# Expert weights in 8 KB rows, and the token gather with its operands exchanged

## The chip, the cores and the metric

The kernel runs on one core of a Trainium2 chip. The metric is device time in microseconds of one execution; what is compared is the median of several executions. In the profile the engines are PE (TensorE; PEld is its weight load), DVE (VectorE), ACT (ScalarE), POOL (GpSimd) and SP (SyncE, which here issues nearly all transfers). "DMA" is the sixteen engines that carry the transfers.

## The reference, cut to what matters

The program is two layers over 256 tokens of width 1024: a mixer (convolution and attention in the first layer, retention in the second), then a mixture of 32 experts, each followed by a layer norm. All arrays are float32. The change lies in the mixture:

```python
def hier_moe(h, rg_w, rg_b, re_w, re_b, w_gate, w_up, w_down):
    ...                                   # each token gets two of 32 experts, with weights
    combine = jnp.einsum('tk,tke->te', w, jax.nn.one_hot(ids, N_EXPERTS, dtype=jnp.float32))
    def expert_step(acc, params):
        wg, wu, wd, cw = params           # 1024x256, 1024x256, 256x1024, one column of combine
        y = (jax.nn.silu(hf @ wg) * (hf @ wu)) @ wd
        return acc + cw[:, None] * y.astype(jnp.float32), None
    acc, _ = lax.scan(expert_step, jnp.zeros(hf.shape, jnp.float32), (w_gate, w_up, w_down, combine.T))
```

Here `h = x * (1 + scale) + shift` (the modulation, one factor and one term per column), and the result goes with x into a layer norm. The expert weights are 3 MB an expert, 100.7 MB a layer; every expert is loaded once in each layer.

## The kernel before

**Routing.** After the mixer's layer norm, `turn_x` transposes x and `router` computes the scores, the two experts of each token and its rank in each expert's list. Each expert has 32 slots; a quad is four experts, so 128 slots, and a layer has eight quads. `select` (DVE, L1710) makes a 0/1 matrix `sel` of 256 tokens by 128 slots for a quad, and `weight` (L1719) the same with the routing weights.

**One quad on PE.** `gather` (L1093) makes the chosen rows of x, transposed: for each of eight column sets k and two token tiles, the x tile is the loaded weight (128x128, its elements 8 apart in memory, since x is read as `(p k)`), and `sel` moves through it. The result lies turned as the experts want it, and ACT modulates it on its way out of PSUM in eight instructions of 128 columns (`gathered`, L810). Then gate and up (L1141): 64 matmuls each, four experts side by side in 32 columns of the array. silu (ACT, L818), product (DVE, L1736), four transposes (L1156, L1158), an eviction (DVE, L1738), the down projection (L1167), the gate of the residual (DVE, L1730), and `scatter` (L1103), which adds the weighted rows back to the tokens. On PE the gather of quad q+1 stands between gate/up and the transposes of quad q; the scatter of quad q stands in quad q+1 behind the first gate or up half.

**The loads.** A layer's weights are 48 chunks of 2 MB, six a quad: two of gate, two of up, two of down. A gate or up chunk holds half of the contraction rows of all four experts; in HBM a partition's rows of one expert lie together, 8 KB, and a chunk takes 4 KB of them. A down chunk holds one of the two row blocks (in the last quad of a layer one column half, 2 KB rows). Chunk 0 lies in spare buffers; the others go through nine places in turn, so chunk n can be loaded when chunk n-9 is used (`chunk_used`, which PE raises after each chunk; SP waits for it at L576's `load_chunk`). One place is split over two buffers with three and one experts, two places are split in halves. SP issues the chunks in order, ahead of need as far as the places allow: in the first layer from chunk 4 on while the mixer ends, in the second chunks 1 to 9 during the retention.

**Order of engines.** Each engine's program is written by hand and in order; semaphores join them. The lines and the names touched are in the functions below.

Of the kernel before, what the change touches and what calls it, by code (L numbers as in the profile page):

```python
# [164 lines left out]
def build(nc, a, out):  # L165
    ctx = ExitStack()
    with ctx:
# [181 lines left out]
        gdiff_ready = sem("gdiff_ready")  # L349
        ediff_ready = sem("ediff_ready")  # L350
# [11 lines left out]
        gath_sb = sem("gath_sb")  # L362
# [97 lines left out]
        def pieces(l, n):  # L460

            if n == 0 or l == 0 and n < PIECED:
                return PER_QUAD
            return 2 if PLACE_ORDER[l][(n - 1) % PLACES] in (SPLIT_PLACE,) + MIXED else 1
# [18 lines left out]
        y_sb = M[:, 1024:2048]  # L483
        turn = [M[:, 2048 + HALF * b:2048 + HALF * (b + 1)] for b in range(2)]
# [38 lines left out]
        wd_k = a["moe_w_down"].rearrange("l e (k p) n -> k (l e) p n", k=KF)  # L523
# [12 lines left out]
        def _(sp):  # L536
# [18 lines left out]
            def load_piece(l, n, e):  # L555

                assert n < (PIECED, 1)[l]
                dst, ld, _ = chunk(l, n)
                src = (wg_d, wu_d)[n // 2][EXPERTS * l + e, :, D * (n % 2):D * (n % 2 + 1)]
                sp.dma_start(dst[e], src).then_inc(ld, 16)  # L560

            def chunk_src(l, n):
                i, r = n // CHUNKS, n % CHUNKS
                four = slice(EXPERTS * l + PER_QUAD * i, EXPERTS * l + PER_QUAD * (i + 1))
                if r < 4:
                    return (wg_d, wu_d)[r // 2][four, :, D * (r % 2):D * (r % 2 + 1)]
                if i < QUADS - 1:
                    return wd_k[r - 4][four]
                rows = slice(KF * four.start, KF * four.stop)
                return wd_d[rows, :, HALF * (r - 4):HALF * (r - 3)]  # L570

            def load_run(at, l, n, e, count):

                ld, src = chunk(l, n)[1], chunk_src(l, n)
                rows = src.shape[0] // PER_QUAD
                sp.dma_start(at.rearrange("p (e n) -> p e n", e=rows * count),  # L576
                             src[rows * e:rows * (e + count)].rearrange("e p n -> p e n")).then_inc(ld, 16)
# [180 lines left out]
            sp.wait_ge(x_ready, 5)  # L758
# [15 lines left out]
        def _(act):  # L774
# [23 lines left out]
            def router(l):  # L798

                act.wait_ge(gdiff_ready, l + 1)  # L800
                act.activation(d4, d4, ACT.Exp).then_inc(exp_ready, 1)
                act.wait_ge(ediff_ready, l + 1)
                act.activation(e_x, e_d, ACT.Exp).then_inc(exp_ready, 1)

            def gathered(l, q):

                for k in range(KD):
                    if k % 4 == 0:
                        act.wait_ge(gath_ps, 2 * q + k // 4 + 1)
                    ins = act.activation(xselT[:, k, :], PS[:, GATH[k // 4], P * (k % 4):P * (k % 4) + P], ACT.Identity,  # L810
                                         bias=mod_c[:, 2 * l + 1, 0, k:k + 1], scale=mod_c[:, 2 * l + 1, 1, k:k + 1])
                    if k % 4 == 3:
                        ins.then_inc(gath_sb, 1)
# [200 lines left out]
        def _(pe):  # L1014
# [70 lines left out]
            def gather(q, b):  # L1085
# [4 lines left out]
                for k in range(KD):  # L1090
                    o = PS[:, GATH[k // 4], P * (k % 4):P * (k % 4) + P]
                    for t in range(TT):
                        ins = pe.matmul(o, xk[:, t, k, :], sel[b][:, t].rearrange("p e s -> p (e s)"), start=(t == 0), stop=(t == TT - 1))  # L1093
                    if k % 4 == 3:
                        ins.then_inc(gath_ps, 1)
# [18 lines left out]
            def quad(l, i):  # L1114
# [18 lines left out]
                for u in range(2):  # L1133
                    for half in range(2):
                        if u == 0:
                            pe.wait_ge(gath_sb, 2 * q + half + 1)
                        w = use_chunk(l, CHUNKS * i + 2 * u + half)
                        for kk in range(KD // 2):
                            k = KD // 2 * half + kk
                            for e in range(PER_QUAD):  # L1140
                                ins = pe.matmul(PS[SLOTS * e:SLOTS * (e + 1), GU, FE * u:FE * (u + 1)],  # L1141
                                                xselT[:, k, SLOTS * e:SLOTS * (e + 1)], w[e][:, FE * kk:FE * (kk + 1)],
                                                start=(k == 0), stop=(k == KD - 1))
# [11 lines left out]
                for k in range(KF):  # L1155
                    pe.transpose(PS[:, TURN, P * k:P * (k + 1)], act_sb[:, P * k:P * (k + 1)], ident)  # L1156
# [3 lines left out]
                ins.then_inc(turn_ps, 1)  # L1160

                pe.wait_ge(turn_sb, q + 1)
                if i + 1 < QUADS:
                    pe.wait_ge(gath_sb, 2 * (q + 2))
                def down(w, k, h, at):
                    for e in range(PER_QUAD):
                        ins = pe.matmul(PS[SLOTS * e:SLOTS * (e + 1), DOWN[h], :],  # L1167
                                        turn[b][:, P * k + SLOTS * e:P * k + SLOTS * (e + 1)],
                                        w[e][:, HALF * at:HALF * (at + 1)], start=(k == 0), stop=(k == KF - 1))
                    return ins  # L1170

                if i < QUADS - 1:
                    for k in range(KF):
                        w = use_chunk(l, CHUNKS * i + 4 + k)
                        ins = down(w, k, 0, 0)
                        if k == KF - 1:
                            ins.then_inc(down_ps, 1)
                        down(w, k, 1, 1).then_inc(chunk_used, 1)
                else:
                    for h in range(2):  # L1180
                        w = use_chunk(l, CHUNKS * i + 4 + h)
                        down(w, 0, h, 0)
                        down(w, 1, h, 1).then_inc(chunk_used, 1)
                        scatter(q, b, h)

            def experts(l):
                gather(QUADS * l, 0)
                for i in range(QUADS):
# [330 lines left out]
        def _(dve):  # L1519
# [115 lines left out]
            def router(l):  # L1635
# [13 lines left out]
                for t in range(TT):  # L1649
                    ch.step(dve.max_index(mi[:, t, :], mx[:, t, :], g_pad[:, t, :]))  # L1650
                dve.tensor_tensor(d4, g_pad[:, :, 0:GROUPS], mx[:, :, 0:1].broadcast_to((P, TT, GROUPS)), ALU.subtract)\
                   .then_inc(gdiff_ready, 1)
# [15 lines left out]
                dve.tensor_tensor(e_d, mx[:, :, 1:2], mx[:, :, 0:1], ALU.subtract).then_inc(ediff_ready, 1)  # L1668
# [466 lines left out]
```

## Time and profile before

| | us |
|---|---|
| median of 3 runs | 875.01 (874.31 to 875.65) |
| the profiled execution | 877.33 |
| its span in the trace | 875.5 |
| mixture, layer 0: first gather to the end of the last scatter | 172.58 to 398.35 |
| mixture, layer 1: the same | 643.56 to 865.47 |
| PE busy, DVE, ACT, POOL | 86%, 43%, 24%, 13% of the span |
| DMA: 307.75 MB | 351 GB/s over the span |

The table's last rows are shares over the whole span and hide that the stages differ: the rows at the end of this part come from views of single stretches. A chain entry such as "211.31 7.82 PE PS L1093 x32" is start, length, engine, and how many instructions; each float32 matmul of the program shows as two instruction records in the trace (a transpose as one), so a gather of 16 matmuls is 32 records.

### The profile page before, as it was taken

What the parts mean: (1) busy time and instruction counts of PE and PEld (TensorE: products, weight loads), DVE (VectorE), ACT (ScalarE), POOL (GpSimd) and SP (SyncE); (2) the same over time, 40 slices, a digit from 0 to 9 for tenths busy, and PEclk for the clock granted to TensorE, in tenths of its full rate; (3) what the DMA queues carried; (4) which work ended last, traced back from release to release, by engine and by line L of the source; (5) the groups of instructions that cost most, each with busy time, mean ns of one, the idle gap of its engine ahead of it and who ended that gap; (6) DMA issues with size and microseconds to landing.
All of it is one profiled execution on the core that took longest, in us unless ns stands there. A gap on an engine that the chain in (4) does not pass through costs nothing.

```text
span 875.5 us, 11989 instructions
## 1 busy us (share of the span) xinstructions
PE 754.9 (86%) x5016; PEld 512.6 (59%) x5016; DVE 379.4 (43%) x711; ACT 207.9 (24%) x413; POOL 113.3 (13%) x54
## 2 busy tenths in 40 slices
PE   4798989799997878877989899989879999877874
PEld 1476854476654544524767788868666666634531
DVE  0576977711111101117779868996831111001104
ACT  0125540130101100102415345555221111101100
POOL 0000430002000000404297300000020000000310
PEclk9899999999999998998999999999979999999996
DMA  9999799999999999995865768699959999999992
GB/s 350 393 390 367 269 339 392 409 408 408 409 409 409 409 409 409 409 390 172 325 242 194 248 232 332 245 362 408 359 220 389 411 409 409 408 409 409 410 398 92
DMA packets 94642, 307.75 MB, mean 351 GB/s; under 512 B 9157, under 2 KB 10214, under 8 KB 94458
## 3 DMA queue, kind: packets, MB, share of 16 engines
q1 hardware_dynamic: 92348, 306.72, 90.8%
q8 instruction: 41, 0.67, 0.3%
q10 hardware_dynamic: 2238, 0.24, 0.2%
q14 instruction: 15, 0.12, 0.0%
HBM read 305.89 MB, written 1.05 MB: 351 GB/s over the span
## 4 chain that ended last, share of the span: by engine, by line
PE 51%; DMA 25%; DVE 7%; POOL 6%; SPq 5%; ACT 3%; issue 2%; DVEq 0%; ACTq 0%; POOLq 0%
PE PS L1093 10%; DMA W<-in_moe_w_up 8%; PE PS L1141 8%; DMA W<-in_moe_w_down 5%; PE PS L1167 5%; SPq L576 5%; PE PS L1103 4%; PE PS L1239 3%; PE PS L1420 3%; PE PS L1421 2%; PE PS L1422 2%; DMA M<-in_moe_w_up 2%; DMA gates<-in_moe_w_up 2%; PE PS L1467 2%; PE PS L1469 2%
## 5 line engine op out<-in xcount | busy, mean ns | idle before, releaser
L1093 PEld LDWEIGHTS PS<-M,x 128*128 128x128 f32 x512 | 123.2, 335 | 7.4 <-issue 5.8
L1093 PE MATMUL PS<-M,x 128*128 128x128 f32 x512 | 126.2, 409 | 1.4 <-DVE M L1710 1.4
L1141 PE MATMUL PS<-W,M 128*32 128x256 f32 x1344 | 94.1, 387 | 24.4 <-DMA W<-in_moe_w_gate 10.2
L1736 DVE TENSOR_TENSOR M<-M,PS 128x256 f32<-128x256 f32 x16 | 6.7, 421 | 220.7 <-ACT M L818 220.7
L1141 PEld LDWEIGHTS PS<-W,M 128*32 128x32 f32 x1344 | 51.5, 111 | 67.0 <-issue 25.1
L1500 DVE TENSOR_TENSOR w_lo<-W,w_hi 128x1024 fp32r<-128x1024 f32 x50 | 77.4, 1585 | 11.0 <-ACT w_hi L940 11.0
L1420 PE MATMUL PS<-w_hi,h_hi 128*128 128x512 f32 x176 | 70.6, 401 | 5.8 <-DVE w_lo L1500 5.8
L810 ACT ACTIVATE M<-PS,mod_c 128x128 f32<-128x128 f32 x128 | 48.2, 457 | 102.3 <-PE PS L1093 102.3
L940 ACT ACTIVATE w_hi<-W 128x1024 fp32r<-128x1024 f32 x50 | 51.6, 1058 | 80.9 <-PE PS L1422 42.8
L818 ACT ACTIVATE M<-PS 128x256 f32<-128x256 f32 x16 | 6.1, 384 | 264.9 <-PE PS L1141 264.9
L1421 PE MATMUL PS<-w_lo,h_hi 128*128 128x512 f32 x176 | 68.7, 390 | 0.0
L1422 PE MATMUL PS<-w_hi,h_lo 128*128 128x512 f32 x176 | 68.6, 390 | 0.0
L1103 PE MATMUL PS<-M 128*128 128x512 f32 x128 | 62.7, 632 | 3.3 <-DVE M L1730 3.3
L1167 PE MATMUL PS<-W,M 128*32 128x512 f32 x352 | 51.5, 660 | 14.8 <-DVE M L1738 10.9
L1141 PE MATMUL PS<-M 128*32 128x256 f32 x592 | 54.8, 389 | 9.5 <-DMA gates<-in_moe_w_gate 3.6
L2084 POOL TENSOR_TENSOR x<-x,ln_g 128x1024 f32<-128x1024 f32 x6 | 15.2, 2525 | 363.3 <-PE PS L1093 328.3
L1738 DVE COPY M<-PS 128x512 f32<-128x512 f32 x16 | 11.1, 692 | 104.8 <-PE PS L1158 104.8
L1103 PEld LDWEIGHTS PS<-M 128*128 128x128 f32 x128 | 23.8, 198 | 37.6 <-issue 29.5
L1730 DVE TENSOR_TENSOR M<-PS,gates 128x512 f32<-128x512 f32 x32 | 22.1, 692 | 53.5 <-PE PS L1167 53.5
L1239 PE MATMUL PS<-hT,W 128*128 128x256 f32 x192 | 44.5, 379 | 0.0
L1141 PEld LDWEIGHTS PS<-M 128*32 128x32 f32 x592 | 27.3, 112 | 28.4 <-issue 14.6
L1420 PEld LDWEIGHTS PS<-w_hi,h_hi 128*128 128x128 f32 x176 | 33.2, 189 | 14.5 <-DVE w_lo L1500 7.5
(298 smaller groups left out, 1103.0 us busy)
## 6 DMA issues: line engine op xcount, KB each, us to landing
W<-in_moe_w_down SPq DMA_DIRECT2D x19, 2048.0 KB, 21.5
W<-in_moe_w_gate SPq DMA_DIRECT2D x17, 2048.0 KB, 20.9
W<-in_moe_w_up SPq DMA_DIRECT2D x15, 2048.0 KB, 23.6
W<-in_ret_w_in SPq DMA_DIRECT2D x24, 1024.0 KB, 6.0
M<-in_ada_mix_w SPq DMA_DIRECT2D x27, 512.0 KB, 7.7
M<-in_ada_ffn_w SPq DMA_DIRECT2D x24, 512.0 KB, 6.5
W<-in_ada_ffn_w SPq DMA_DIRECT2D x24, 512.0 KB, 5.3
W<-in_ada_mix_w SPq DMA_DIRECT2D x20, 512.0 KB, 9.0
```

Source lines behind the costliest of these rows:

```text
L576: sp.dma_start(at.rearrange("p (e n) -> p e n", e=rows * count), src[rows * e:rows * (e + count)].rearrange("e p n -> p e n")).then_inc(ld ...
L810: ins = act.activation(xselT[:, k, :], PS[:, GATH[k // 4], P * (k % 4):P * (k % 4) + P], ACT.Identity, bias=mod_c[:, 2 * l + 1, 0, k:k + 1 ...
L940: act.activation(w_hi[q % 4][:, :], raw, ACT.Copy).then_inc(w_hi_ready, 1)
L1093: ins = pe.matmul(o, xk[:, t, k, :], sel[b][:, t].rearrange("p e s -> p (e s)"), start=(t == 0), stop=(t == TT - 1))
L1103: ins = pe.matmul(PS[:, Z[2 * h + t], :], turn[b][:, 2 * P + P * t:2 * P + P * (t + 1)], y_sb[:, HALF * h:HALF * (h + 1)], start=(q % QUAD ...
L1141: ins = pe.matmul(PS[SLOTS * e:SLOTS * (e + 1), GU, FE * u:FE * (u + 1)], xselT[:, k, SLOTS * e:SLOTS * (e + 1)], w[e][:, FE * kk:FE * (kk ...
L1167: ins = pe.matmul(PS[SLOTS * e:SLOTS * (e + 1), DOWN[h], :], turn[b][:, P * k + SLOTS * e:P * k + SLOTS * (e + 1)], w[e][:, HALF * at:HALF ...
L1239: ins = pe.matmul(PS[:, bank, 256 * half:256 * half + 256], w_conv[j][:, k, P * c:P * (c + 1)], hT[:, k, :], start=(k == 0), stop=(k == KD ...
L1420: pe.matmul(PS[:, n % 4, :], h_hi[:, tok], hi[:, k, :], start=(kk == 0), stop=False)
L1421: pe.matmul(PS[:, n % 4, :], h_hi[:, tok], lo[:, k, :], start=False, stop=False)
L1422: ins = pe.matmul(PS[:, n % 4, :], h_lo[:, tok], hi[:, k, :], start=False, stop=(kk == KD - 1))
L1500: eng.tensor_tensor(w_lo[q % 4][:, :], half_raw(q)[0], w_hi[q % 4][:, :].bitcast(F32), ALU.subtract)\
```

## The change

1. A chunk now holds the whole 8 KB rows of two experts (gate, up), and the same for down, whose row blocks are cut as `(p k)` instead of `(k p)`; the transposes of the activations read every second column to match. The last quad's down chunks keep their 2 KB rows. The early pieces (chunks 0 to 3 of layer 0, chunk 0 of layer 1) stay at 4 KB, as do the odd halves in the split place, which now takes three transfers instead of two. A pass over gate or up needs both of its chunks from the start, and gives both back at its end; the two down chunks likewise.
2. The gather makes `sel` the weight and moves x: four matmuls of 512 columns. The rows come out unturned; DVE copies each bank to SBUF and PE turns it with four transposes. The modulation is split: DVE does the first four column sets, ACT the last four.
3. On DVE the three instructions that make the routing weights move behind the first gather's work. The variance of the second token tile moves ahead of the first tile's normalisation in the retention's layer norm, and one wait of SP counts one higher.

```diff
             def chunk_src(l, n):
...
-                if r < 4:
-                    return (wg_d, wu_d)[r // 2][four, :, D * (r % 2):D * (r % 2 + 1)]
...
+                return (wg_d, wu_d, wd_p)[r // 2][four.start + 2 * (r % 2):four.start + 2 * (r % 2 + 1)]
...
+                if e % 2 == 0 and count % 2 == 0:
+                    sp.dma_start(at.rearrange("p (e n) -> p e n", e=count // 2),
+                                 src[e // 2:(e + count) // 2].rearrange("e p n -> p e n")).then_inc(ld, 16)
+                    return
...
-            sp.wait_ge(x_ready, 5)
+            sp.wait_ge(x_ready, 6)
...
             def gathered(l, q):
...
-                for k in range(KD):
-                    if k % 4 == 0:
-                        act.wait_ge(gath_ps, 2 * q + k // 4 + 1)
...
+                act.wait_ge(gath_ps, 2 * q + 2)
+                for k in range(KD // 2, KD):
...
-                        ins = pe.matmul(o, xk[:, t, k, :], sel[b][:, t].rearrange("p e s -> p (e s)"), start=(t == 0), stop=(t == TT - 1))
...
+                        ins = pe.matmul(PS[:, GATH[h], :].rearrange("p (k r) -> p k r", k=KD // 2), sel[b][:, t].rearrange("p e s -> p (e s)"),
+                                        xk[:, t, KD // 2 * h:KD // 2 * (h + 1), :], start=(t == 0), stop=(t == TT - 1))
+                    ins.then_inc(picked_ps, 1)
+
+            def turn_gathered(q, h):
+
+                pe.wait_ge(picked_sb, 2 * q + h + 1)
+                for k in range(KD // 2):
+                    ins = pe.transpose(PS[:, GATH[h], P * k:P * (k + 1)], picked(q, h)[:, P * k:P * (k + 1)], ident)
+                ins.then_inc(gath_ps, 1)
...
+                    w = use_chunk(l, CHUNKS * i + 2 * u) + use_chunk(l, CHUNKS * i + 2 * u + 1)
...
-                        ins.then_inc(chunk_used, 1)
+                                if k == KD - 1 and e % 2:
+                                    ins.then_inc(chunk_used, 1)
...
                     gather(q + 1, 1 - b)
+                    turn_gathered(q + 1, 0)
...
+                if i + 1 < QUADS:
+                    turn_gathered(q + 1, 1)
...
+            def gathered(l, q):
+
+                for h in range(2):
+                    dve.wait_ge(picked_ps, 2 * q + h + 1)
+                    dve.tensor_copy(picked(q, h), PS[:, GATH[h], :]).then_inc(picked_sb, 1)
+                dve.wait_ge(gath_ps, 2 * q + 1)
+                for k in range(KD // 2):
+                    ins = dve.tensor_scalar(xselT[:, k, :], PS[:, GATH[0], P * k:P * (k + 1)],
+                                            mod_c[:, 2 * l + 1, 1, k:k + 1], mod_c[:, 2 * l + 1, 0, k:k + 1], ALU.mult, ALU.add)
+                ins.then_inc(gath_even, 1)
...
+                if i + 1 < QUADS:
+                    gathered(l, q + 1)
                 dve.wait_ge(turn_ps, q + 1)
...
                 select(l, 0, 0)
+                gathered(l, QUADS * l)
+                token_weights()
                 select(l, 1, 1)
...
-            normal(2, 0)
             variance(2, 1)
+            normal(2, 0)
             normal(2, 1)
```

PE from the end of gate/up of quad 1 to the scatter in quad 2, before. L1093 is the gather, L1156 and L1158 the transposes of the activations and of the weighted selection, L1167 down, L1141 gate and up, L1103 the scatter.

```order
L1141 MATMUL PS<-M 32x256 x2
L1093 MATMUL PS<-M,x 128x128 x16
L1156 MATMUL PS<-cst,M 128x128 x2
L1158 MATMUL PS<-cst,M 128x128 x2
L1167 MATMUL PS<-W,M 32x512 x16
L1141 MATMUL PS<-W,M 32x256 x32
L1103 MATMUL PS<-M 128x512 x4
```

The same place after. L1112 is the gather, L1120 the turning of a gathered half, L1185 and L1187 the transposes, L1202 down, L1167 gate and up, L1129 the scatter.

```order
L1167 MATMUL PS<-M 32x256
L1112 MATMUL PS<-x,M 128x512 x4
L1120 MATMUL PS<-cst,M 128x128 x4
L1185 MATMUL PS<-cst,M 128x128 x2
L1187 MATMUL PS<-cst,M 128x128 x2
L1120 MATMUL PS<-cst,M 128x128 x4
L1202 MATMUL PS<-W,M 32x512 x16
L1167 MATMUL PS<-W,M 32x256 x32
L1129 MATMUL PS<-M 128x512 x4
```

Four wide matmuls stand where sixteen narrow ones stood, and the second half is turned behind the transposes of the quad that is being finished.

DVE at the start of a layer's mixture, before: the routing weights (L1686 to L1688), the rank (L1692), the selections of quads 0 and 1 (L1710) and their weighted forms (L1719).

```order
L1686 TENSOR_TENSOR M<-M 128x64
L1687 TENSOR_TENSOR M<-M 128x64
L1688 TENSOR_TENSOR M<-M 128x64
L1692 SCALAR_TENSOR_TENSOR M<-PS,M 128x64
L1710 TENSOR_TENSOR M<-cst,M 128x128 x4
L1719 TENSOR_TENSOR M<-M 128x128 x4
L1698 TENSOR_REDUCE over_f<-PS 128x1
```

The same after: L1724 the rank, L1748 the selections, L1764 the copies of the gathered rows, L1767 the modulation, L1728 to L1730 the routing weights, L1757 the weighted forms.

```order
L1724 SCALAR_TENSOR_TENSOR M<-PS,M 128x64
L1748 TENSOR_TENSOR M<-cst,M 128x128 x2
L1764 COPY M<-PS 128x512 x2
L1767 TENSOR_SCALAR M<-PS,mod_c 128x128 x4
L1728 TENSOR_TENSOR M<-M 128x64
L1729 TENSOR_TENSOR M<-M 128x64
L1730 TENSOR_TENSOR M<-M 128x64
L1748 TENSOR_TENSOR M<-cst,M 128x128 x2
L1757 TENSOR_TENSOR M<-M 128x128 x4
L1736 TENSOR_REDUCE over_f<-PS 128x1
```

The first gather now needs one selection alone, and two copies and four modulations stand on DVE between it and the rest.

SP's issues of chunks 4 to 8 of layer 0, before (three places are split).

```order
L576 DMA W<-in_moe_w_down 128x4x1024
L576 DMA M<-in_moe_w_down 128x2x1024
L576 DMA W<-in_moe_w_down 128x2x1024
L576 DMA W<-in_moe_w_gate 128x4x1024
L576 DMA M<-in_moe_w_gate 128x3x1024
L576 DMA gates<-in_moe_w_gate 128x1024
L576 DMA M<-in_moe_w_up 128x4x1024
```

The same after; L593 issues whole 8 KB rows, L598 the parts of the split place.

```order
L593 DMA W<-in_moe_w_down 128x2x2048
L593 DMA M<-in_moe_w_down 128x2048
L593 DMA W<-in_moe_w_down 128x2048
L593 DMA W<-in_moe_w_gate 128x2x2048
L598 DMA M<-in_moe_w_gate 128x2048
L598 DMA M<-in_moe_w_gate 128x1024
L598 DMA gates<-in_moe_w_gate 128x1024
L593 DMA M<-in_moe_w_up 128x2x2048
```

The order of the transfers is the same, each run of 1024 floats that was half a row is now part of 2048.

## Rows read from the trace of the kernel before

**Rows 1.** The page's GB/s of DMA in 40 equal slices of the span.
```profile
GB/s 350 393 390 367 269 339 392 409 408 408 409 409 409 409 409 409 409 390 172 325 242 194 248 232 332 245 362 408 359 220 389 411 409 409 408 409 409 410 398 92
```

**Rows 2.** Stretches: length, busy time (instructions) by engine, clock, DMA share, GB/s.
```profile
156.00:200.00 44.00, 37.62 (x337) 27.73 (x332) 18.09 (x77) 11.52 (x26) 1.81 (x1) 0.92 1.03 409
257.00:376.00 119.00, 98.91 (x790) 61.14 (x787) 12.67 (x28) 13.59 (x36) 9.40 (x4) 0.93 1.03 409
645.00:650.00 5.00, 5.00 (x23) 5.00 (x23) 0.12 (x1) 1.51 (x4) 5.00 (x2) 0.52 0.34 135
670.00:675.00 5.00, 5.00 (x81) 2.84 (x73) 1.39 (x2) 0.00 (x0) 0.00 (x0) 1.00 1.01 359
750.00:842.00 92.00, 72.13 (x629) 45.37 (x632) 9.28 (x20) 10.20 (x27) 9.43 (x4) 1.00 1.03 409
```

**Rows 3.** The chain that ended last, in order of time: start, us, what.
```profile
200.63 3.45 PE PS L1141 x64
204.09 3.63 PE PS L1103 x8
211.31 7.82 PE PS L1093 x32
220.77 3.64 PE PS L1167 x32
235.08 7.81 PE PS L1093 x32
...
643.56 7.92 PE PS L1093 x32
```

**Rows 4.** DMA packets at 270 to 300 us, in 4 KB rows; share of 16 engines.
```profile
DMA packets 3108, 12.25 MB, mean 408 GB/s; under 512 B 123, under 2 KB 123, under 8 KB 3106
q1 hardware_dynamic: 3106, 12.22, 102.0%
```

**Rows 5.** The same at 847 to 852 us: the last down chunks, 2 KB rows.
```profile
DMA packets 950, 1.94 MB, mean 387 GB/s; under 512 B 15, under 2 KB 15, under 8 KB 950
q1 hardware_dynamic: 950, 1.94, 105.2%
```

**Rows 6.** The same at 405.4 to 406.6 us: the decay table, 8 KB rows.
```profile
DMA packets 60, 0.49 MB, mean 410 GB/s; under 512 B 0, under 2 KB 0, under 8 KB 0
q1 hardware_dynamic: 60, 0.49, 97.4%
```

**Rows 7.** Timeline, 158 to 197 us: start, us, engine, line, operation.
```profile
158.45 1.05 PE L1050 MATMUL PS<-cst,x 128*128 128x128 f32 x7 [1.08 <-DVE x L1615]
...
195.19 0.38 PE L1156 MATMUL PS<-cst,M 128*128 128x128 f32 x2
195.39 1.51 ACT L810 ACTIVATE M<-PS,mod_c 128x128 f32<-128x128 f32 x4 [2.31 <-PE PS L1093]
195.82 0.69 DVE L1738 COPY M<-PS 128x512 f32<-128x512 f32 x1 [7.38 <-PE PS L1158]
```

**Rows 8.** Timeline of SP's issues, 655 to 674 us.
```profile
655.12 2.10 SPq L576 DMA_DIRECT2D W<-in_moe_w_down  x2
...
669.95 0.37 SPq L576 DMA_DIRECT2D M<-in_moe_w_gate  x1
```

**Rows 9.** Timeline of the end of layer 0's mixture.
```profile
382.16 0.41 PE L1141 MATMUL PS<-W,M 128*32 128x256 f32 x2 [1.12 <-DMA M<-in_moe_w_up]
...
387.67 3.23 PE L1167 MATMUL PS<-W,M 128*32 128x512 f32 x16 [1.96 <-DMA W<-in_moe_w_down]
...
396.37 1.98 PE L1103 MATMUL PS<-M 128*128 128x512 f32 x4 [0.81 <-DVE M L1730]
```

**Rows 10.** Timeline of the end of layer 1's mixture.
```profile
846.49 0.41 PE L1141 MATMUL PS<-W,M 128*32 128x256 f32 x2 [1.28 <-DMA M<-in_moe_w_up]
...
856.44 3.78 PE L1103 MATMUL PS<-M 128*128 128x512 f32 x4 [0.80 <-DVE M L1730]
...
863.49 1.98 PE L1103 MATMUL PS<-M 128*128 128x512 f32 x4 [0.82 <-DVE M L1730]
```

More of the change, by code:

```diff
@@ L361, in build @@
         gath_ps = sem("gath_ps")
[L362 removed]
+        gath_even = sem("gath_even")
+        gath_odd = sem("gath_odd")
         silu_ready = sem("silu_ready")
@@ L564, in chunk_src, with last_down @@
                 four = slice(EXPERTS * l + PER_QUAD * i, EXPERTS * l + PER_QUAD * (i + 1))
-                if r < 4:
-                    return (wg_d, wu_d)[r // 2][four, :, D * (r % 2):D * (r % 2 + 1)]
[L567 to L570, printed above, removed]
-            def load_run(at, l, n, e, count):
[L574 to L577, printed above, removed]
+                return (wg_d, wu_d, wd_p)[r // 2][four.start + 2 * (r % 2):four.start + 2 * (r % 2 + 1)]
+            def last_down(l, n):
+                last, h = KF * EXPERTS * (l + 1), n % CHUNKS - 4
+                return wd_d[last - KF * PER_QUAD:last, :, HALF * h:HALF * (h + 1)]
+            def load_run(at, l, n, e, count):
+                ld = chunk(l, n)[1]
+                if n >= LAYER_CHUNKS - 2:
+                    sp.dma_start(at.rearrange("p (e n) -> p e n", e=KF * count),
+                                 last_down(l, n)[KF * e:KF * (e + count)].rearrange("e p n -> p e n")).then_inc(ld, 16)
+                    return
+                src = chunk_src(l, n)
+                if e % 2 == 0 and count % 2 == 0:
+                    sp.dma_start(at.rearrange("p (e n) -> p e n", e=count // 2),
+                                 src[e // 2:(e + count) // 2].rearrange("e p n -> p e n")).then_inc(ld, 16)
+                    return
+                for j in range(0, count, 2):
+                    width = D * min(2, count - j)
+                    sp.dma_start(at[:, D * j:D * j + width],
+                                 src[(e + j) // 2, :, D * (e % 2):D * (e % 2) + width]).then_inc(ld, 16)
             def load_three(l, n):
@@ L1181, in quad @@
                         w = use_chunk(l, CHUNKS * i + 4 + h)
-                        down(w, 0, h, 0)
-                        down(w, 1, h, 1).then_inc(chunk_used, 1)
+                        for k in range(KF):
+                            for e in range(PER_QUAD):
+                                ins = pe.matmul(PS[SLOTS * e:SLOTS * (e + 1), DOWN[h], :],
+                                                turn[b][:, P * k + SLOTS * e:P * k + SLOTS * (e + 1)],
+                                                w[e][:, HALF * k:HALF * (k + 1)], start=(k == 0), stop=(k == KF - 1))
+                        ins.then_inc(chunk_used, 1)
                         scatter(q, b, h)
@@ L1187, in experts @@
                 gather(QUADS * l, 0)
+                for h in range(2):
+                    turn_gathered(QUADS * l, h)
                 for i in range(QUADS):
@@ L2055, in _ @@
             residual(2, 1)
+            variance(2, 1)
             normal(2, 0)
-            variance(2, 1)
             normal(2, 1)
```

72 lines of the change are left out of this document (38 added, 34 removed).

## The prediction, made before the changed kernel ran

> **What bounds the kernel now.** I read the GB/s slices of the page first [rows 1]. In slices 8 to 17 and 31 to 38, the greater part of both mixtures, the DMA engines move 408 to 410 GB/s and never more: a ceiling. The reader is to see how flat it is. The windows [rows 2] say the same, with a DMA share of 1.03 whatever PE does. Next I asked whether PE could be the bound beside it, since it is busy 86% of the span. The chain [rows 3] has PE's gathers of two successive quads at 211.31 and 235.08 us, so PE could finish a quad every 23.8 us. A quad's weights are 6 x 2.097 = 12.58 MB, at 409 GB/s 30.8 us. So in the steady part PE waits for the loads, with 7 us a quad to spare, and PE work saved there is worth nothing.
>
> The ends of the stages differ. Layer 0's loads run from chunk 4 (issued near 150 us) to 382 us without a gap: at 156 to 200 us, around the first gather, DMA is at 409 already [rows 2]. In layer 1 all places are full, DMA falls to 135 GB/s at 645 to 650 us, and it starts again when the first gate half has been used: SP issues chunks 10 and 11 at 655.12 [rows 8]. From there to the last up chunk at 846 us [rows 10] the time is bytes over rate. So three things count: the rate, the few us from layer 1's first gather to its first released chunk, and the two tails behind the last up chunk.
>
> **The rate.** A 4 KB packet takes 164 ns: 30 us x 16 engines x 1.02 / 2983 packets, of the 3106 in the window those of weights [rows 4]. A 2 KB packet takes 90 ns: 5 x 16 x 1.052 / 935 [rows 5]. The decay table is the only transfer in 8 KB rows: 60 packets in 1.2 us at 97.4%, 312 ns each [rows 6]. 8192 B x 16 / 311.7 ns is 420.5 GB/s; with the share of 1.02 that the weights show, 429. A line through the other two sizes (84.7 and 160.2 ns of wall time per packet and engine) gives 311 ns, 421. I take 423: the short window gives its low value alone, and the line lies near it. That is 3.3% less time per byte.
>
> What gains is what is loaded after saturation begins. Layer 0: chunks 4 to 45 are 88.1 MB, less 5.2 MB for the halves of five split-place chunks that keep 4 KB rows, so 82.8 MB: 202.5 us at 409, 195.8 at 423, -6.7 us. Layer 1: chunks 10 to 45, 75.5 less 4.2 is 71.3 MB: 174.3 to 168.5, -5.8. Together **-12.5** (420.5: -10.3; 429: -17.6).
>
> The rows show 387 GB/s at 2 KB and 409 at 4 KB, 5.7% apart [rows 4, 5]. The Trainium skill (DMA: Bandwidth & Descriptors, "Why small descriptors are slow (HBM only)") gives each packet a fixed cost of about three cycles beside the 32-byte beats of its data; 4 to 8 KB would then bring about 1.1%, an estimate by that page, some -4 us in place of -12.5. By it 2 to 4 KB would bring 2.3%, and the rows show more than twice that; the measurement decides.
>
> **The gather.** Its sixteen narrow matmuls take 7.82 us at full clock and 7.92 at granted clock 0.52 [rows 2, 3]: what sets it is not the clock, it is the weight side, 244 ns a record. The new ones, 512 columns, are of the shape of the scatter: eight records in 3.63 us [rows 3], 0.454 each, and at the low level four records in 3.78 [rows 10], 0.945 each. So G, the gather, is 3.63 us at full clock and 7.6 at half. Two steps then stand behind it that did not: four transposes (two took 0.38 [rows 7], I take 0.6 for four at pace) and four modulations (four on ACT 1.51 [rows 7]; I give DVE's at most that), with the copies (0.69 [rows 7]) largely beside the second half of the gather. Until layer 1's first gate matmul that makes 5.7 us if the clock is full, 7.7 if the first half runs cold, 9.9 if all does, against 7.9 before: -2.2 to +2.0. The engine is at 0.52 there and at 1.00 by 670 [rows 2], so I take the middle, **0**. The moved routing weights free at most 0.15 us of DVE ahead of the first selection and the variance 0.2 us, both beside PE's rank; nothing. In the same place a pass now releases both chunks at its end, not one in the middle; but DMA's dip to 359 GB/s at 670 to 675, where chunk 13 (SP at 669.95 [rows 8]) was released late, should go: its release then comes 17.6 us after the gather begins with G = 3.63, and the queue empties at 20. A dip of 50 GB/s over 5 us is 0.6 us, so **-0.6**. In layer 0 the gather is hidden: the queue holds 8 to 9 us of loads.
>
> In the steady part a quad on PE costs 17.7 + G: two gate/up passes 3.55 and 3.5, scatter 3.63, down 3.64 [rows 3], 1.4 for three sets of transposes and 2.0 for the waits between. That is 21.3 against 29.8 of DMA; 7 to 8 us of cover hide the copies, the turning and the split modulation. At G = 12 that cover is gone.
>
> The one open price is x as moving operand with elements 32 B apart: no row shows it. Lower bound zero, 0.454 a record; the nearest row, seven transposes that read x so spaced, goes at 0.15 us each against 0.19 for contiguous ones [rows 7], but there x is the weight side's operand. Upper bounds: the surplus of the old gather's weight (244 against 113 ns for 128 at the contiguous pace), 131 ns per 128, once, makes 0.978 a record and G = 7.8; paid in each of two passes of a record, 1.50 and G = 12. I take zero, as the transposes show none. The Trainium skill (SBUF — State Buffer, "Door 1: The DMA port swizzle", its note on cachelines) speaks against the change: an access that crosses into a new 16-byte line pays, and each element of x lies in a new one. By it the first or the third rival below would hold, 866 or 917; the transposes in [rows 7] have not paid it.
>
> **The tails.** The last up chunk lands at L. Before, half the up pass was done by then, the second half followed, and layer 0 ended at L+16.2 (382.16 to 398.35 [rows 9]), layer 1 at L+19.0 (846.49 to 865.47 [rows 10]), the latter with a scatter of 3.78 at the low clock. Now the whole pass (3.45) and the adds before silu (about 1.8, an estimate from the scatters' pace) stand behind L: silu at L+5.3; 2.3 to down, then 1.8, 0.8, 1.8, 1.8, 0.8 and 2.0 for halves, gates and scatters: L+17.0. Layer 0: **+0.8** (up to +4.6 if it runs cold). Layer 1: **-2.0** if more work in a row holds the clock at its high level, +1.8 if not. Sum -1.2.
>
> **Sum.** -6.7 - 5.8 - 0.6 - 1.2 = -14.3. The profiled execution took 877.33, so 863.0; it stands 2.3 over the median of 875.01, and on the medians the forecast is 860.7, **861**. A measurement of this kernel can tell about 0.2% from no change, 1.75 us: under 873.3 is faster, over 876.8 slower.
>
> **Rivals.**
> Strided x costs once, G = 7.8. PE is then at 25.5 us a quad, still under DMA, so only layer 1's start pays: +2.0 ahead of the first gate, and chunk 13's release at 23.4 us behind the gather's start against a queue that empties at 20.1, +3.3 less the old dip's 0.6. Sum -9.0: 866. For it: weights so spaced do cost. Against: the transposes.
>
> 8 KB rows are no faster, or half so: the change's main part doesn't do what it is for. The per-packet cost that 2 to 4 KB saved may be spent by then, and the only 8 KB row is a transfer of 60 packets. With a third of the gain, -4 us, and no other error 869; with none 873; I take 871.
>
> Slower: strided x costs in both passes, G = 12. PE takes 17.7 + 12 = 29.7 a quad, as long as DMA, but begins later: DMA has 8 to 9 us of loads ahead when the first gather starts, and that head start is used up. PE then runs back to back: eight quads from the first gather (172.58, and 643.56 [rows 3]) at 17.7 + G, and about 9.1 for the last quad's end behind its down, end layer 0 at 323.3 + 8G and layer 1 at 794.3 + 8G, against 398.4 and 865.5 now. It decides from G of about 9.1; at 12 it is some 21 us a layer, +42: 917. For it: two records of one matmul each read the moving operand anew. Against: the same transposes.
>
> **How the numbers follow.** Forecast 0.50; strided price once 0.23; rate 0.14; slower 0.10; the rest, better than 856 or unforeseen waits, 0.03. Range: the low end is 429 GB/s (-19.4, 856); the high end takes in 866 and 871 and ends at 873, leaving the slower case and the rest out. Faster: 0.50 + 0.23 + 0.13 = 0.86; the same 0.04; slower 0.10.
>
> **What will show it.** The profile after should show packets of 8 KB and over and about 423 GB/s where 409 stood (257 to 376, 750 to 842 us); 409 to 412 is the rate rival. The gather's record at 0.45 us, 0.98 or 1.5 tells the strided cases apart, and PE's period per quad (21.3, 25.5 or 30). Layer 1: first gate some 8 us behind the gather's start, no dip after chunk 13. Tails of 17 us behind the last up chunk in both layers, with full clock in the last. The prediction is wrong as a whole if DMA shows gaps in the steady part: then the release of two chunks at once, not the rate, sets the pace.

## The result, and the profile after

The changed kernel takes 870.77 us (median of 9, 868.54 to 873.68) against 876.31 (median of 9) for the kernel before: ratio 0.995, interval 0.9929 to 0.997. Repeated later on another occasion it was 0.9947 (0.9927 to 0.9967). The interval leaves out 1, so it is faster, by some 4.4 us on the ratio (5.5 between the medians): a third of the 14.3 that were forecast.

The steady part first, in the page's GB/s in 40 slices:

```profile
GB/s 352 393 390 365 268 330 376 419 418 420 419 420 420 421 419 421 419 373 127 309 221 233 249 228 342 250 354 391 355 250 297 403 422 419 421 419 421 420 405 136
```

The ceiling of [rows 1] has moved from 409 to 420. The stretches of [rows 2], with those around layer 1's start (columns as there):

```profile
156.00:200.00 44.00, 36.62 (x280) 17.96 (x280) 23.34 (x87) 8.40 (x18) 1.80 (x1) 0.96 1.02 419
257.00:376.00 119.00, 100.96 (x774) 43.60 (x764) 22.93 (x52) 7.54 (x20) 9.40 (x4) 0.99 1.01 419
...
645.00:650.00 5.00, 5.00 (x7) 1.17 (x6) 0.69 (x1) 0.00 (x0) 0.00 (x0) 0.92 0.30 126
...
655.00:660.00 5.00, 5.00 (x93) 3.42 (x85) 0.00 (x0) 0.09 (x1) 5.00 (x2) 1.00 0.51 154
...
670.00:675.00 5.00, 4.46 (x52) 2.06 (x56) 2.23 (x6) 0.34 (x1) 0.00 (x0) 1.00 0.61 251
...
750.00:842.00 92.00, 79.76 (x627) 34.45 (x620) 17.00 (x39) 5.66 (x15) 9.41 (x4) 0.98 1.01 420
```

The dip at 670 to 675, 359 GB/s before, was forecast to vanish and is 251. Its main cause stands in the chain that ended last, against [rows 3]:

```profile
214.62 7.53 PE PS L1112 x8
225.33 3.64 PE PS L1202 x32
...
236.06 3.59 PE PS L1167 x64
239.65 7.54 PE PS L1112 x8
...
642.87 7.71 PE PS L1112 x8
```

The new gather takes 7.5 us, at the high clock too (PEclk is 1.00 from 200 to 257 us), not 3.63. A quad on PE takes 25.0 us (214.62 to 239.65): longer than the 23.8 before, and still under DMA's 30.

SP's issues at layer 1's start, against [rows 8]:

```profile
656.45 3.77 SPq L593 DMA_DIRECT2D W<-in_moe_w_down  x2
660.27 0.47 SPq L593 DMA_DIRECT2D W<-in_moe_w_gate  x1
674.20 0.34 SPq L593 DMA_DIRECT2D M<-in_moe_w_gate  x1
```

Counted from the first gather, chunk 10 is issued after 13.6 us (656.45 - 642.87) where it was 11.6, and chunk 13 after 31.3 where it was 26.4.

The tails, against [rows 9, 10], from PE's timeline:

```profile
377.42 0.41 PE L1167 MATMUL PS<-M 128*32 128x256 f32 x2 [0.61 <-DMA M<-in_moe_w_up]
...
389.20 3.78 PE L1129 MATMUL PS<-M 128*128 128x512 f32 x4 [0.79 <-DVE M L1779]
...
395.80 1.98 PE L1129 MATMUL PS<-M 128*128 128x512 f32 x4 [0.82 <-DVE M L1779]
...
843.96 0.42 PE L1167 MATMUL PS<-W,M 128*32 128x256 f32 x3 [1.33 <-DMA M<-in_moe_w_up]
...
859.48 1.98 PE L1129 MATMUL PS<-M 128*128 128x512 f32 x4 [0.81 <-DVE M L1779]
```

Layer 0 ends 20.4 us behind its last up chunk (397.78), with one scatter at the low level of PE's clock (PEclk 0.50 from 389.2 to 393.0 us, which is 1.2 GHz; 1.00 is 2.4 GHz); layer 1 17.5 us behind (861.47).

Two profiles of each kernel (the second ones are experiments 5 and 9) give this account, in us; the change is between the means:

| stretch | before | after | change | forecast |
|---|---|---|---|---|
| start to layer 0's first gather | 172.6, 172.6 | 172.7, 173.8 | +0.7 | 0 |
| to its last up chunk | 209.6, 208.3 | 204.7, 204.5 | -4.3 | -6.7 |
| to its end | 16.2, 15.5 | 20.4, 17.5 | +3.1 | +0.8 |
| to layer 1's first gather | 245.2, 247.1 | 245.1, 244.9 | -1.2 | 0 |
| to its last up chunk | 202.9, 203.7 | 201.1, 201.0 | -2.2 | -6.4 |
| to its end | 19.0, 18.9 | 17.5, 17.5 | -1.5 | -2.0 |
| to the end of the span | 10.0, 10.0 | 10.4, 10.4 | +0.4 | 0 |

### The profile page after: what moved, and what is told of

It is laid out like the page before. It is cut to its first block, busy times and chain, and to the rows that moved or that the text cites. A ratio compares the mean times of both kernels' runs of the same rounds, so it can differ in the third digit from the quotient of the medians.

```text
span 871.9 us, 11548 instructions
## 1 busy us (share of the span) xinstructions
PE 757.5 (87%) x4760; PEld 435.6 (50%) x4760; DVE 421.6 (48%) x807; ACT 183.9 (21%) x349; POOL 113.2 (13%) x54
## 4 chain that ended last, share of the span: by engine, by line
PE 47%; DMA 24%; DVE 10%; POOL 6%; SPq 6%; ACT 3%; issue 2%; DVEq 0%; ACTq 0%; POOLq 0%
PE PS L1167 9%; PE PS L1112 9%; DMA W<-in_moe_w_gate 6%; DMA M<-in_moe_w_up 6%; DMA W<-in_moe_w_up 4%; PE PS L1129 4%; PE PS L1202 3%; SPq L593 3%; DMA M<-in_ada_mix_w 3%; PE PS L1456 3%; PE PS L1457 3%; PE PS L1458 3%; PE PS L1503 2%; PE PS L1505 2%; PE PS L1504 2%
## 5 line engine op out<-in xcount | busy, mean ns | idle before, releaser
L1167 PE MATMUL PS<-W,M 128*32 128x256 f32 x1344 | 113.2, 390 | 12.8 <-DMA W<-in_moe_w_up 5.1
L1112 PE MATMUL PS<-x,M 128*128 128x512 f32 x128 | 121.6, 1107 | 0.6 <-DVE M L1748 0.6
L1167 PE MATMUL PS<-M 128*32 128x256 f32 x592 | 86.0, 384 | 7.9 <-DMA W<-in_moe_w_up 4.1
L1167 PEld LDWEIGHTS PS<-W,M 128*32 128x32 f32 x1344 | 64.4, 112 | 46.5 <-issue 28.6
L1764 DVE COPY M<-PS 128x512 f32<-128x512 f32 x32 | 22.1, 691 | 97.2 <-PE PS L1112 97.2
L1129 PE MATMUL PS<-M 128*128 128x512 f32 x128 | 61.5, 622 | 3.2 <-DVE M L1779 3.2
L1112 PEld LDWEIGHTS PS<-x,M 128*128 128x128 f32 x128 | 25.5, 209 | 73.8 <-issue 73.0
L1202 PE MATMUL PS<-W,M 128*32 128x512 f32 x288 | 43.6, 594 | 15.8 <-DVE M L1789 15.8
L1167 PEld LDWEIGHTS PS<-M 128*32 128x32 f32 x592 | 42.7, 111 | 28.1 <-issue 18.3
L831 ACT ACTIVATE M<-PS,mod_c 128x128 f32<-128x128 f32 x64 | 24.0, 456 | 143.8 <-PE PS L1120 143.8
L1129 PEld LDWEIGHTS PS<-M 128*128 128x128 f32 x128 | 23.3, 194 | 36.0 <-issue 28.3
```

What stands on the lines that cost most here:

```text
L831: ins = act.activation(xselT[:, k, :], PS[:, GATH[1], P * (k % 4):P * (k % 4) + P], ACT.Identity, bias=mod_c[:, 2 * l + 1, 0, k:k + 1], sc ...
L1112: ins = pe.matmul(PS[:, GATH[h], :].rearrange("p (k r) -> p k r", k=KD // 2), sel[b][:, t].rearrange("p e s -> p (e s)"), xk[:, t, KD // 2 ...
L1129: ins = pe.matmul(PS[:, Z[2 * h + t], :], turn[b][:, 2 * P + P * t:2 * P + P * (t + 1)], y_sb[:, HALF * h:HALF * (h + 1)], start=(q % QUAD ...
L1202: ins = pe.matmul(PS[SLOTS * e:SLOTS * (e + 1), DOWN[h], :], turn[b][:, P * k + SLOTS * e:P * k + SLOTS * (e + 1)], w[2 * e + k][:, HALF * ...
```

## The experiments

Ratios are to the kernel before, on the same chip.

**1. The rows alone** (chunks, `chunk_src`, `load_run`, both chunks waited for and given back together; the gather, ACT and DVE as before).

```diff
-                    return (wg_d, wu_d)[r // 2][four, :, D * (r % 2):D * (r % 2 + 1)]
+                return (wg_d, wu_d, wd_p)[r // 2][four.start + 2 * (r % 2):four.start + 2 * (r % 2 + 1)]
...
-                        ins.then_inc(chunk_used, 1)
+                                if k == KD - 1 and e % 2:
+                                    ins.then_inc(chunk_used, 1)
```

> The 8 KB rows alone, with the old gather and the old order on DVE and ACT. Theory A (the rate gains as seen, 420 GB/s in place of 409, and what the whole change lost again it lost through the gather and through cold tails): 420 GB/s in the steady stretches; layer 1's first chunk is released as early as before (655 us), only chunk 13 comes some 2 us later, since both down chunks are now given back at the end; so 5 to 8 us under the kernel before, ratio 0.991 to 0.994, as fast as the whole change or a little faster. Theory B (giving chunks back at the end of a pass is what ate the gain): no faster than the whole change, 0.995 or above, with DMA as empty at layer 1's start as in the whole change.

868.06 us, ratio 0.9925 (0.9903 to 0.9947). SP's issues of chunks 10 and 13 from the timeline (the first gather begins at 640.42):

```profile
652.02 3.77 SPq L584 DMA_DIRECT2D W<-in_moe_w_down  x2
...
668.51 0.34 SPq L584 DMA_DIRECT2D M<-in_moe_w_gate  x1
```

Chunk 10 at 11.6 us as before, chunk 13 at 28.1, 1.7 later than before: giving both chunks back at the end of a pass delays chunk 13 by that. The rows alone gain 2.2 us more than the whole change by the ratios, but the intervals overlap; what decides is chunk 10, which is issued as early as before. So theory A stands and B falls: something else in the change gives gain back.

**2. The gather alone** (4 KB rows and halves as before; gather, turning, copies, modulation as after).

```diff
-                return (wg_d, wu_d, wd_p)[r // 2][four.start + 2 * (r % 2):four.start + 2 * (r % 2 + 1)]
+                if r < 4:
+                    return (wg_d, wu_d)[r // 2][four, :, D * (r % 2):D * (r % 2 + 1)]
```

> The new gather alone (selection as weights, x moving, copies and turning, modulation split), with the old 4 KB rows and the old giving back of chunks. Theory A: 409 GB/s, gather 7.5 us, and 1 to 3 us slower than the kernel before, ratio 1.001 to 1.004, by the later first releases in layer 1. Theory B: the gather costs nothing, since PE has cover: 0.999 to 1.000.

876.56 us, ratio 1.0025 (1.0004 to 1.0047): the gather's part makes the kernel slower, as theory A has it. Its SP issues (first gather at 642.88):

```profile
656.40 2.10 SPq L585 DMA_DIRECT2D W<-in_moe_w_down  x2
...
672.57 0.37 SPq L585 DMA_DIRECT2D M<-in_moe_w_gate  x1
```

13.5 and 29.7 us: +2.0 and +3.3 by the gather. With the 1.7 of experiment 1 that is the +4.9 of the whole change on chunk 13; the two parts add up.

**3. x unspaced** (the whole change, only the moving operand is read otherwise; the experts then get x's columns in another order, so the result is not the reference's).

```diff
-                        ins = pe.matmul(PS[:, GATH[h], :].rearrange("p (k r) -> p k r", k=KD // 2), sel[b][:, t].rearrange("p e s -> p (e s)"),
-                                        xk[:, t, KD // 2 * h:KD // 2 * (h + 1), :], start=(t == 0), stop=(t == TT - 1))
+                        ins = pe.matmul(PS[:, GATH[h], :], sel[b][:, t].rearrange("p e s -> p (e s)"),
+                                        x[:, t, HALF * h:HALF * (h + 1)], start=(t == 0), stop=(t == TT - 1))
```

> The whole change, but the gather reads 512 neighbouring columns of x instead of every eighth, so the experts get columns in another order; nothing else differs. Theory A (the price is the spacing of the moving operand): a gather of eight records takes 3.6 us at full clock instead of 7.5, layer 1's first chunk is released 2 to 3 us earlier, the DMA gap around chunk 13 goes, and the time falls by 4 to 6 us from the whole change, ratio to before about 0.989. Theory C (512 columns through the selection cost 7.5 us whatever the spacing, or the low clock does): gather 7.5, ratio 0.995 as before.

866.04 us, ratio 0.9916 (0.9888 to 0.9945): 3.0 us under the whole change by the ratios, 4.7 by the medians. PE's timeline at layer 1's first two gathers:

```profile
637.34 5.08 PE L1112 MATMUL PS<-x,M 128*128 128x512 f32 x8
...
651.62 3.70 PE L1112 MATMUL PS<-x,M 128*128 128x512 f32 x8
```

Same instruction, same shape, same clock: 3.70 us where the spaced operand takes 7.59. The first one began at the low clock (PEclk 0.50 from 637.3 to 640.0). This settles the price: spaced elements in the moving operand double the record, 0.95 against 0.46 us. That the Trainium skill (SBUF — State Buffer, "Door 1: The DMA port swizzle") has each access pay that crosses to a new 16-byte line agrees with these two numbers. The spaced transposes of experiment 4, 1.16 us for eight, show no price of that size.

**4. Unspaced x, the reference's columns** (the spacing moved into the turning, which now needs both copies).

```diff
-                for k in range(KD // 2):
-                    ins = pe.transpose(PS[:, GATH[h], P * k:P * (k + 1)], picked(q, h)[:, P * k:P * (k + 1)], ident)
+                rows = y_sb if q % QUADS else M[:, 0:D]
+                for j in range(KD // 2):
+                    of_k = rows.rearrange("s (p k) -> s k p", k=KD)[:, KD // 2 * h + j, :]
+                    ins = pe.transpose(PS[:, GATH[h], P * j:P * (j + 1)], of_k, ident)
```

> The reference's own columns again, and still no spaced moving operand: the gather moves 512 neighbouring columns of x, both banks are copied, and the spacing is taken up by the turning, whose transposes read every eighth column. Theory A: gather 3.6 us, transposes at 0.15 to 0.25 each, so 4 to 6 us under the whole change, ratio to before 0.989 to 0.990. Rival: the transposes pay for the spacing in their weight loads what the gather saved (8 x 0.5 us): no gain over the whole change, 0.995.

868.93 us, ratio 0.9943 (0.9922 to 0.9965): the expected 4 to 6 us did not come, though theory A's parts did: a short gather and cheap transposes, so the rival's reason falls too. PE at layer 1's start:

```profile
640.12 5.47 PE L1112 MATMUL PS<-x,M 128*128 128x512 f32 x8
646.37 1.16 PE L1122 MATMUL PS<-cst,M 128*128 128x128 f32 x8 [0.79 <-DVE M L1766]
649.08 0.38 PE L1169 MATMUL PS<-M 128*32 128x256 f32 x1 [1.56 <-DVE M L1769]
...
656.13 3.70 PE L1112 MATMUL PS<-x,M 128*128 128x512 f32 x8
```

The gather is short and eight spaced transposes cost only 1.16 us, but at the start nothing lies beside them: copy of the second bank, turning, modulation, 9.0 us from the gather to the first gate matmul (before 7.8, whole change 9.9, experiment 3 7.2). Its chunk 13 comes at 27.1 us, so most of the gap is closed. The times can't tell it from the whole change (0.6 us by the ratios, 2 by the medians, within the intervals), but the profiles can: from layer 1's first gather to the end of its last up pass they show 206.8 and 206.7 us for the changed kernel (the second in experiment 5), 203.2 in experiment 3 and 204.4 here. In layer 0 the same stretch takes 210.4, 210.2, 210.6 and 210.8: there the spacing costs nothing that shows.

**5. The changed kernel again.** No edit.

> The changed kernel once more, for a second profile. Theory D: the stretches at the low clock fall at other places from one execution to the next, so layer 0's tail, 20.4 us behind the last up chunk in the first profile with a scatter of 3.78 us, takes about 17.5 us here with scatters of 2.0, and the mixture's other terms (420 GB/s, gather 7.5 us, layer 1's first gather to its last up chunk 201 us) stay. Rival: the low clock sits in layer 0's tail each time, because the new order brings it there: 20.4 again.

871.69 us, ratio 0.9947. The first scatter of layer 0's tail:

```profile
389.22 1.98 PE L1129 MATMUL PS<-M 128*128 128x512 f32 x4 [0.81 <-DVE M L1779]
```

Its last up chunk landed at 378.35 and the layer ended at 395.86, 17.5 behind; the first profile's 20.4 was the same work, part of it at the low clock. So theory D holds for this kernel's layer 0.

**6. The last up chunks in halves** (4 KB rows of four experts, half a pass each; rest as changed).

```diff
+                if n >= LAYER_CHUNKS - 4:
+                    last, h = EXPERTS * (l + 1), n % 2
+                    sp.dma_start(at.rearrange("p (e n) -> p e n", e=count),
+                                 wu_d[last - PER_QUAD + e:last - PER_QUAD + e + count, :, D * h:D * (h + 1)].rearrange("e p n -> p e n")).then_inc(ld, 16)
+                    return
...
+                        if cut:
+                            w = use_chunk(l, CHUNKS * i + 2 * u + half)
```

> The whole change, but each layer's last two up chunks are halves of all four experts again (4 KB rows), so that half of the up pass can run before the last chunk lands. Theory T1 (the tails are longer because the whole up pass waits for the last chunk): 1.9 us of the pass and 1.9 us of adds come out from behind the landing, some 3 to 4 us a layer, ratio to the changed kernel 0.992. Theory T2 (the last quad is bound by PE: from the last gate chunk a pass, a scatter, the adds and the up pass are 15 us of PE in a row, against 10 us of loads): at most 1 to 2 us in all, ratio 0.998 or above.

867.25 us, ratio 0.9921 (0.9894 to 0.9948). PE in the last quad of layer 0, from the last gate chunk:

```profile
364.66 0.41 PE L1176 MATMUL PS<-W,M 128*32 128x256 f32 x2 [0.34 <-DMA gates<-in_moe_w_gate]
...
366.52 3.70 PE L1134 MATMUL PS<-M 128*128 128x512 f32 x8
...
372.02 1.98 PE L1160 MATMUL PS<-x,cst 128*128 128x512 f32 x4
...
375.80 1.98 PE L1160 MATMUL PS<-x,cst 128*128 128x512 f32 x4
...
380.61 0.44 PE L1196 MATMUL PS<-cst,M 128*128 128x128 f32 x2 [0.96 <-DVE M L1796]
```

From 364.66 to the up pass's end at 379.65 PE waits for nothing: 15.0 us in a row, as T2 says. The gain, 4.4 us by the medians against experiment 5 and 2.3 by the ratios (the intervals overlap), lies between T1's 6 to 8 and T2's 1 to 2: from the first gather to the end of the up pass it is 2.6 us in layer 0 and 1.5 in layer 1.

**7. Another order in the last quad** (the scatter ahead of gate, all adds between gate and up; rest as changed).

```diff
-                    if i and n == (0 if i == QUADS - 1 else 1):
+                    if i and n == (-1 if i == QUADS - 1 else 1):
...
-                    if i == QUADS - 1 and n in (1, 2):
+                    if i == QUADS - 1 and n == 1:
```

> The whole change with another order in the last quad of each layer: the scatter of the quad before stands ahead of the gate pass (in PE's wait for the last gate chunks), and all adds of x stand between gate and up. Loads as in the whole change. Theory T2: the PE work between the last gate chunk and the end of the up pass falls from 15 to 11 us and the up pass again waits for its chunk; 2 to 4 us over both layers, ratio to the changed kernel about 0.996. Theory T1: only the adds (1.9 us) come out from behind the landing in each layer, the scatter was hidden: also some 4 us, but the last up pass then starts at the time at which it starts now. Told apart by what the last up pass waits for, PE's order or the DMA.

867.05 us, ratio 0.9913 (0.9882 to 0.9943), 3.0 us under experiment 5 by the ratios, 4.6 by the medians (the intervals overlap). What the up pass waits for in layer 0:

```profile
376.26 0.41 PE L1170 MATMUL PS<-M 128*32 128x256 f32 x2 [0.98 <-DMA M<-in_moe_w_up]
```

It waits for its chunk, but so it does in the changed kernel (0.61 us in the first profile, 0.55 in the second), and it starts as late: 204.1 us behind the first gather against 204.7 and 204.5, in layer 1 201.0 against 201.1 and 201.0. What is new is that it then runs whole in 3.7 us, as the adds no longer stand inside it. That is T1's sign, not T2's: the scatter was hidden, and the adds came out from behind the landing. Experiments 6 and 7 take out PE work that stood behind the landing, in two ways.

**8. Rows alone, with 6 and 7 together.** The edits are those of 1, 6 and 7.

> The parts that pay, put together: 8 KB rows with the old gather, the last up chunks as halves, and the other order in the last quad. Theory A with T2: the 7 us of the rows alone, and 3 to 4 us in each layer's tail, so 861 to 863, ratio to before 0.984 to 0.987. If the tails are bound by something else (the clock, the last down chunks): as the rows alone, 0.9925.

864.84 us, ratio 0.9872 (0.9844 to 0.99), just outside the slow edge of what was expected. The profiled execution is the slowest of the four (867.95, the others 863.6 to 864.9), and its tail in layer 0 shows two reasons:

```profile
381.33 3.64 PE L1211 MATMUL PS<-W,M 128*32 128x512 f32 x16 [1.96 <-DMA W<-in_moe_w_down]
385.77 3.78 PE L1121 MATMUL PS<-M 128*128 128x512 f32 x4 [0.80 <-DVE M L1761]
```

With the up pass out of the way the last down chunk is what lands late (1.96 us), and down and the first scatter run at the low clock (PEclk 0.50).

**9. The kernel before again.** No edit.

> The kernel before once more, for a second profile. Both theories have 409 GB/s, a gather of 7.9 us and 38 to 39 us from layer 1's first gather until 72 MB of its weights are left. Theory D (the low clock falls at other places in each execution): the tails, 16.2 and 19.0 us behind the last up chunk in the first profile, are 13.7 to 16 here, so that the first profile overstated what a warm tail gives back. Rival: 16.2 and 19.0 again, and the tails are a property of the old order.

Ratio 1.0018 (0.9996 to 1.0041), no difference. The starts of down in both tails:

```profile
386.32 1.92 PE L1167 MATMUL PS<-W,M 128*32 128x512 f32 x16 [1.96 <-DMA W<-in_moe_w_down]
```

```profile
852.61 3.64 PE L1167 MATMUL PS<-W,M 128*32 128x512 f32 x16 [1.93 <-DMA W<-in_moe_w_down]
857.05 3.78 PE L1103 MATMUL PS<-M 128*128 128x512 f32 x4 [0.80 <-DVE M L1730]
```

Layer 0's tail is 15.5 us here (16.2), at the high clock; layer 1's is 18.9 against 19.0, at the low clock. So for layer 1 the rival holds: both profiles of the old order end it cold.

**10. Experiment 4 with 6 and 7.** The edits are those of the three.

> The gather with neighbouring columns and spaced turning, 8 KB rows, the last up chunks as halves and the other order in the last quad. Theory A: gather 3.7 us, layer 1's start as in the kernel before (38.7 us from the first gather until 72 MB are left), tails 13.7 us behind the last up chunk where the clock is high: 861 to 864, ratio to before 0.984 to 0.987, level with the version that keeps the old gather, since in the steady part PE's time is covered in both. Rival: PE with 4 us less work a quad is idle more, runs at the low clock more often and loses in the tails: 866 or above.

863.82 us, ratio 0.9877 (0.9837 to 0.9917), level with 8: 4 us less gather in each quad bring nothing that can be measured, as DMA bounds.

**11 and 12. Fillers in the last quad**, in 8 and in 10 (before the transposes, before down, before each scatter).

```diff
+            def filler(bank):
+                pe.matmul(PS[:, bank, 0:448], ident, x[:, 0, 0:448], start=True, stop=True)
```

> The 8 KB rows with the old gather and the new tail, plus four matmuls of 448 columns in each layer's last quad that only fill PE's waits for DVE behind the up pass (their results are overwritten). Theory F (PE's waits in the tail bring the low clock that cost up to 5 us in its profile): no scatter of 3.8 us in the tails, and 2 to 4 us under the same kernel without them, ratio to before about 0.984. Rival: the low stretches follow from the waits in the quads before, the fillers change nothing: ratio 0.987, or up to 1 us slower by the fillers themselves.

> The same fillers in the version with neighbouring columns and spaced turning. Theory F: its tails at the high clock in the profile, and no slower than without them. Rival: as without them, or up to 1 us slower.

863.05 us, ratio 0.9871 (0.9832 to 0.9911), and 862.96, ratio 0.9866 (0.9826 to 0.9907). Both profiles show all four tails at the high clock, as theory F has it, 13.6 to 13.8 us behind the up pass's end, where experiment 8 had 17.1 and 15.9; but experiment 10 without fillers had 13.6 and 13.2, and the 2 to 4 us expected of 11 did not come: 0.9871 against 0.9872. Whether fillers hold the clock stays open; they do no harm that shows. By the medians these two are the fastest versions, some 1.3% under the kernel before and 0.8% under the changed one; by the intervals 8, 10, 11 and 12 are level.

## Why the prediction was off

**The bound** was read rightly: the loads set the pace, before and after, at a flat ceiling, and no release shows as a gap in the steady part.

**The rate** was a mis-sized term: 423 GB/s taken, 420 measured. In the 30 us of [rows 4] the changed kernel has

```profile
DMA packets 1804, 12.59 MB, mean 420 GB/s; under 512 B 142, under 2 KB 142, under 8 KB 397
...
q1 hardware_dynamic: 1802, 12.55, 101.0%
```

1407 packets of 8 KB and 255 of 4 KB; less 255 x 164 ns, 315 ns for 8 KB, near the decay table's 312. But the share fell from 102 to 101%, so the line through wall times (421) was the better guide than 429. The 420 is a mean with the 4 KB halves in it, so it goes with all of 88.1 and 75.5 MB: -5.6 and -4.8 where -6.7 and -5.8 stood, 2.1 us less. From the issue of chunk 4 (149.94, and 150.82 after) to the last up chunk layer 0 shows 232.2 and 226.6 us, -5.6 (-4.7 in the second profiles). From the first gather it is only -4.3, as chunk 4 was issued later in both, by 0.9 and 2.3 us; why is not shown. The fixed cost per packet in the Trainium skill (DMA: Bandwidth & Descriptors, "Why small descriptors are slow (HBM only)") would have made 1.1%, an estimate by that page; the rows show 2.7%, and the measurement decides.

**The gather** is the step that failed. "I take zero, as the transposes show none" carried the price of a weight-side operand over to the moving one. Experiment 3 shows the price of the first rival, 0.95 us a record and G = 7.59 (7.8 there). Experiment 4 shows that the transposes are indeed cheap: the row was right and was the wrong neighbour. It differed in more than the side, as the weight loads of the kernel before show (180 to 260 us: the gather's spaced x, and the scatter's weight of the same size, not spaced):

```profile
L1093 PEld LDWEIGHTS PS<-M,x 128*128 128x128 f32 x100 | 24.2, 334 | 1.6 <-issue 1.6
...
L1103 PEld LDWEIGHTS PS<-M 128*128 128x128 f32 x24 | 4.3, 189 | 5.5 <-issue 5.5
```

A spaced weight of an ordinary matmul took 334 ns to load, an unspaced one 189. The loads of transposes differ less: 194 ns spaced (experiment 4), 145 unspaced (the changed kernel). By these rows ordinary matmuls paid for the spacing on either side, and the old gather was the row to go by; no run changes the old gather's spacing alone. That 0.978, the upper bound taken from it, comes near 0.95 does not show that both prices have one cause.

**Layer 1's start** followed from that. Forecast -0.6; measured +2.0 until chunk 10 is issued, and the gaps around chunk 13 and after it (251, 365 and 356 GB/s in windows of 5 us) are about 3.4 us of transfer where the kernel before lost 0.8. (The terms of the prediction's 17.6 us add up from the first gate matmul, not from the gather as it says. From there chunk 13 took 21.5 us, and 18.6 before; 17.6 with 7.59 in place of 3.63 makes 21.6. And it was the second gate half that released chunk 10 before, not the first: 3.7 us behind the first gate matmul in both kernels.) So +4.6 in place of -0.6. Together with -4.8 that is -0.2, and the stretch shows -2.2. Of these 2 us some 0.9 are bytes: between the first gather and the landing of the last up chunk 78.5 and 78.6 MB had moved before, 78.2 twice after. The rest is not traced.

**The tails.** L+17.0 was forecast and 17.5 came, in three of four; the fourth, 20.4, ran into the low clock (experiment 5). For layer 1, -2.0 against -1.5. For layer 0, +0.8 against +1.3 to +2.0 at the high clock and +4.2 in the profile shown: the upper bound of +4.6 had named it. Experiments 6 and 7 show that a part of this term could have been spared, 1.5 to 2.6 us a layer in their profiles.

**The sum.** By the table the forecast missed 2.4 us in layer 0's stretch (1.1 the rate, the rest mostly the later issue), 4.2 in layer 1's (1.0 the rate, 5.2 the start, less the 2), 2.3 and 0.5 in the tails. That turns -14.3 into -5.0, the difference between the mean spans of the two profiles of each; the ratio has -4.4. The gather is the largest miss with a wrong reason, and not all of it: experiment 3, with the gather as short as forecast, gains 7.4 us by its ratio, so some 3 of the missing 10 are the spacing. The first rival (866) named the mechanism and had the rate too high like the forecast. That the median meets the second rival's 871 is chance: 8 KB rows did move 420 GB/s. The third, a price in both passes, is excluded by 7.59. The variance and the routing weights were not tried alone: PE waits 0.07 us for the first selection, 0.17 before, in line with the at most 0.15 us given to them.

## What to carry to other kernels

Price a new operand from a row of the same kind of instruction that reads the same spacing on the same side; a transpose was no bound for a matmul here. Look at the weight loads (PEld) beside the matmuls: they showed a price that the pace of the transposes hid. When transfers set the pace, a slower step matters only where the queue is empty, so look for the first release after a full buffer and for the work behind the last landing, and keep both apart from the steady sum. Merging two half loads into one wait moves work behind the last landing; keep the halves for the last pass.

## What the runs showed that I had not expected

A moving operand with elements 32 B apart doubles a record of 512 columns (0.95 against 0.46 us), while eight transposes that read their operand so spaced cost 1.16 us, as much as two times four contiguous ones (0.62 and 0.66). And the tails of one kernel differ by 3 us between executions through the place where the low clock falls (20.4 and 17.5 us for the same work), which is two thirds of what the change gained in all.
